# The third token tile of a gather in four blocks of partitions, added by one full-size product

### Which function is being tuned?

```python
h = jnp.concatenate([meta, x], axis=1)              # 16 + 256 tokens
for l in range(2):
    m = conformer_conv(h, ...) if l == 0 else diff_attention(h, ...)
    h = layernorm(ALPHA * h + m)
    # two experts of the best group of four, weights c
    f = sum_e c[e] * ((silu(h @ w1[e]) * (h @ w3[e])) @ w2[e])
    h = layernorm(ALPHA * h + f)
return h[:, 16:]
```

### What does the change do?

In the first layer the 16 tokens of the third tile are moved from PSUM into a new buffer of 256 columns, one quarter of the 1024 columns at the head of each of four blocks of 32 partitions; GpSimd fills the rest of it with zeros. The 0/1 matrices for it are four tiles of 32 columns, which together make one matrix of 128 x 128: one full product adds the 16 tokens to all four quarters of the item's rows. To place the tokens' positions in the four blocks, four small products copy them ahead of the first gather, and VectorE adds a large number where a partition is not of a block. The positions of the full tiles lie behind those of the blocks. One warm-up product ahead of the first gather is left out in the first layer.

```diff
+    block, within = np.arange(P)[:, None] // SLOTS, np.arange(P)[:, None] % SLOTS
+    put("other_block", np.tile(((block != np.arange(QUARTERS)[None]) | (within >= META)) * 1.0e6, (1, 2)))
...
-        pick = view(1152, 3, SLOTS)
-        peq = view(1248, 6, SLOTS)
+        BLOCKS = QUARTERS
+        peq, pick = view(384, BLOCKS + 2, SLOTS), view(576, BLOCKS + 2, SLOTS)
+        tok_blocks = view(1184, 256)
...
-        rk, bs, pos = sm(6), sm(6), sm(6)
+        rk, bs, pos = sm(6), sm(6), sm(2 * (BLOCKS + 3), 2, BLOCKS + 3)
...
                     scale(l)
+                    pool.wait_ge(sem("picks_ready"), 1)
+                    pool.memset(tok_blocks, 0.0).then_inc(sem("tok_zero"), 1)
...
-                for j in range(TILES[l]):
-                    rows = min(P, TOKENS[l] - j * P)
+                for j in range(2):
                     for q in range(QUARTERS):
-                        last = pe.matmul(ps[SLOTS * q:SLOTS * (q + 1), 2, 0:256], pick[0:rows, j, :],
-                                         tok[0:rows, j, q * 256:(q + 1) * 256], start=(j == 0), stop=(j == TILES[l] - 1),
+                        last = pe.matmul(ps[SLOTS * q:SLOTS * (q + 1), 2, 0:256], pick[:, BLOCKS + j, :],
+                                         tok[:, j, q * 256:(q + 1) * 256], start=(j == 0), stop=(j == TILES[l] - 1),
                                          skip_group_check=True)
+                if l == 0:
+                    last = pe.matmul(ps[:, 2, 0:256], pick[:, 0:BLOCKS, :].rearrange("p q s -> p (q s)"), tok_blocks,
+                                     start=False, stop=True, skip_group_check=True)
                 last.then_inc(sem(f"xg_ready{l}"), 1)
...
-                pe.wait_ge(sem("tok_ready"), 6 if l == 0 else 10)
+                pe.wait_ge(sem("tok_ready"), 6 + QUARTERS if l == 0 else 14)
                 tokens(0, 0)
-                keep_warm(2, 2 if l == 0 else 1)
+                if l == 0:
+                    keep_warm(2, 1)
+                    pe.wait_ge(sem("picks_ready"), 2)
+                    for q in range(BLOCKS):
+                        last = pe.matmul(ps[SLOTS * q:SLOTS * (q + 1), 7, 128:130], ident[0:META, 0:SLOTS],
+                                         pos[0:META, :, BLOCKS + 2], start=True, stop=True, skip_group_check=True)
+                    last.then_inc(sem("ranks_ready"), 1)
+                else:
+                    keep_warm(2, 1)
                 gather(l, 0, True)
...
+                act.wait_ge(sem("tok_zero"), 2)
+                for q in range(QUARTERS):
+                    move(tok_blocks[SLOTS * q:SLOTS * q + META, :],
+                         ps[0:META, 4 + q // 2, (q % 2) * 256:(q % 2 + 1) * 256]).then_inc(sem("tok_ready"), 1)
                 weight_exps(l)
...
                 if l == 0:
-                    step(dve.tensor_tensor(pos2, pos2, cst("far").rearrange("p (c n) -> p c n", c=2), ALU.add))
+                    dve.tensor_tensor(pos2, pos2, cst("far").rearrange("p (c n) -> p c n", c=2), ALU.add).then_inc(sem("picks_ready"), 1)
+                    dve.wait_ge(sem("picks_ready"), 2)
+                    dve.wait_ge(sem("ranks_ready"), 2)
+                    step(dve.tensor_tensor(pos[:, :, 0:BLOCKS], ps[:, 7, 128:130].unsqueeze(2).broadcast_to([P, 2, BLOCKS]),
+                                           cst("other_block").rearrange("p (c q) -> p c q", c=2), ALU.add))
                 pick_item(l, 0, True)
...
             def pick_item(l, g, first):
-                n = TILES[l]
+                lo, hi = (0, BLOCKS)[l], BLOCKS + 2
+                n, last = hi - lo, BLOCKS + TILES[l]
...
-                for c in range(2):
-                    ins = dve.tensor_tensor(eq[:, c], cst("slot").unsqueeze(1).broadcast_to([P, n, SLOTS]),
-                                            pos2[:, c, 0:n].unsqueeze(2).broadcast_to([P, n, SLOTS]), ALU.is_equal)
+                for c, eq in enumerate((pick, peq)):
+                    ins = dve.tensor_tensor(eq[:, lo:hi, :], cst("slot").unsqueeze(1).broadcast_to([P, n, SLOTS]),
+                                            pos[:, c, lo:hi].unsqueeze(2).broadcast_to([P, n, SLOTS]), ALU.is_equal)
...
-                dve.tensor_tensor(pick[:, 0:n, :], eq[:, 0], eq[:, 1], ALU.add).then_inc(sem(f"pick_ready{l}"), 1)
-                dve.tensor_scalar(pos2[:, :, 0:n], pos2[:, :, 0:n], -float(SLOTS), None, ALU.add).then_inc(sem(f"pos_next{l}"), 1)
+                dve.tensor_tensor(pick[:, lo:hi, :], pick[:, lo:hi, :], peq[:, lo:hi, :], ALU.add).then_inc(sem(f"pick_ready{l}"), 1)
+                dve.tensor_scalar(pos[:, :, lo:last], pos[:, :, lo:last], -float(SLOTS), None, ALU.add).then_inc(sem(f"pos_next{l}"), 1)
```

More of the change, by code:

```diff
@@ L722, in route @@
                 n = TILES[l]
-                pe.wait_ge(sem("picks_ready"), (1, 3)[l])
+                pe.wait_ge(sem("picks_ready"), (1, 4)[l])
                 pe.matmul(ps[:, 6, 0:16 * n], cst("ones"), Asum[:, 0:n, :], start=True, stop=True).then_inc(sem("totals_ready"), 1)
@@ L1044, in _ @@
             project_rows(1, 1, range(6, HEADS))
-            pe.wait_ge(sem("picks_ready"), 2)
+            pe.wait_ge(sem("picks_ready"), 3)
             pe.matmul(ps[:, 6, 0:16], cst("ones"), Asum[:, 0:1, :], start=True, stop=True).then_inc(sem("totals_ready"), 1)
@@ L1569, in post_and_route @@
                 made_ahead = begin(dve.tensor_tensor(ahead, ahead, items16, ALU.mult))
-                dve.wait_ge(sem("ranks_ready"), l + 1)
+                dve.wait_ge(sem("ranks_ready"), (1, 3)[l])
                 pr, pb = prod4(PROD4, (2, n, 16)), prod4(PROD, (2, n, 16))
-                rk2, bs2, pos2 = (t.rearrange("p (c n) -> p c n", c=2)[:, :, 0:n] for t in (rk, bs, pos))
+                rk2, bs2 = (t.rearrange("p (c n) -> p c n", c=2)[:, :, 0:n] for t in (rk, bs))
+                pos2 = pos[:, :, BLOCKS:BLOCKS + n]
                 for c in range(2):
@@ L1639, in pick_item @@
                     dve.wait_ge(sem(f"pos_next{l}"), g)
-                eq = peq[:, 0:2 * n, :].rearrange("p (c n) s -> p c n s", c=2)
-                pos2 = pos.rearrange("p (c n) -> p c n", c=2)
-                for c in range(2):
-                    ins = dve.tensor_tensor(eq[:, c], cst("slot").unsqueeze(1).broadcast_to([P, n, SLOTS]),
-                                            pos2[:, c, 0:n].unsqueeze(2).broadcast_to([P, n, SLOTS]), ALU.is_equal)
+                for c, eq in enumerate((pick, peq)):
+                    ins = dve.tensor_tensor(eq[:, lo:hi, :], cst("slot").unsqueeze(1).broadcast_to([P, n, SLOTS]),
+                                            pos[:, c, lo:hi].unsqueeze(2).broadcast_to([P, n, SLOTS]), ALU.is_equal)
                 ins.then_inc(sem(f"peq_ready{l}"), 1)
                 dve.wait_ge(sem(f"peq_ready{l}"), g + 1)
-                dve.tensor_tensor(pick[:, 0:n, :], eq[:, 0], eq[:, 1], ALU.add).then_inc(sem(f"pick_ready{l}"), 1)
-                dve.tensor_scalar(pos2[:, :, 0:n], pos2[:, :, 0:n], -float(SLOTS), None, ALU.add).then_inc(sem(f"pos_next{l}"), 1)
+                dve.tensor_tensor(pick[:, lo:hi, :], pick[:, lo:hi, :], peq[:, lo:hi, :], ALU.add).then_inc(sem(f"pick_ready{l}"), 1)
+                dve.tensor_scalar(pos[:, :, lo:last], pos[:, :, lo:last], -float(SLOTS), None, ALU.add).then_inc(sem(f"pos_next{l}"), 1)
             def move_gathered(l, g, first):
```

### Where does the old version spend its time?

One profiled execution on the slowest core, in us unless ns is written; L12 is line 12 of the kernel. 1 busy time (PEld: TensorE's weight loads), 2 busy tenths in 40 slices (PEclk: granted clock), 3 DMA queues, 4 the chain that ended last, 5 costly groups with the idle time before them and its releaser, 6 DMA issues.

```text
span 736.4 us, 18845 instructions
## 1 busy us (share of the span) xinstructions
PE 677.8 (92%) x7535; PEld 422.1 (57%) x7536; DVE 298.1 (40%) x933; ACT 206.3 (28%) x546; POOL 26.9 (4%) x35
## 2 busy tenths in 40 slices
PE   6999789979999999997699999999998999999995
PEld 5888458754555555553338747856554555555551
DVE  0899931266222212221063403777248312212226
ACT  1643141152222212220051001477421222222211
POOL 3100000030000000000210000000000000000011
PEclk9999999989999999998799999999997999999999
DMA  9999331502799799999799900000109965926944
GB/s 300 305 398 408 156 143 46 204 37 108 275 399 416 290 416 378 360 361 360 272 368 389 365 0 1 1 1 1 58 4 390 413 257 225 412 106 225 414 158 163
DMA packets 62342, 176.42 MB, mean 240 GB/s; under 512 B 3336, under 2 KB 17425, under 8 KB 62305
## 3 DMA queue, kind: packets, MB, share of 16 engines
q1 hardware_dynamic: 52720, 158.41, 56.6%
q0 software_dynamic: 2992, 10.36, 4.0%
q10 hardware_dynamic: 6593, 7.15, 2.9%
HBM read 164.11 MB, written 11.80 MB: 239 GB/s over the span
## 4 chain that ended last, share of the span: by engine, by line
PE 71%; DMA 17%; DVE 6%; issue 3%; ACT 2%; POOL 1%; SPq 0%; DVEq 0%; ACTq 0%; POOLq 0%
PE ps L767 15%; DMA ring<-in_moe_w 14%; PE ps L781 8%; PE ps L562 8%; PE ps L741 5%; PE ps L685 4%; PE ps L915 4%; PE ps L891 4%; PE ps L982 3%; PE ps L829 3%; PE ps L657 2%; PE ps L668 2%; DMA ring<-in_conv_w_pw 2%; PE ps L950 1%; DVE work L1665 1%
## 5 line engine op out<-in xcount | busy, mean ns | idle before, releaser
L767 PE MATMUL ps<-ring,work 128*32 128x256 f32 x2816 | 164.9, 386 | 16.9 <-DMA ring<-in_moe_w 10.6
L767 PEld LDWEIGHTS ps<-ring,work 128*32 128x32 f32 x2816 | 95.1, 111 | 79.5 <-issue 24.9
L1075 ACT ACTIVATE work<-ps 128x256 f32<-128x256 f32 (+6 forms) x148 | 53.3, 374 | 233.4 <-PE ps L781 81.1
L1663 DVE TENSOR_TENSOR work<-work,ps 128x128 f32<-128x128 f32 x44 | 12.6, 287 | 219.6 <-ACT work L1182 202.0
L781 PE MATMUL ps<-ring,work 128*32 128x256 f32 x1408 | 85.1, 382 | 4.7
L741 PE MATMUL ps<-tok,work 128*32 128x256 f32 (+1 forms) x968 | 66.6, 390 | 0.7 <-issue 0.4
L1396 DVE SCALAR_TENSOR_TENSOR work<-work,wdw 128x272 f32<-128x272 f32 x150 | 65.1, 498 | 1.0
L781 PEld LDWEIGHTS ps<-ring,work 128*32 128x32 f32 x1408 | 41.2, 109 | 35.8 <-DVE work L1665 13.1
L562 PE MATMUL ps<-xT,ring 128*128 128x272 f32 x256 | 59.3, 393 | 1.4 <-DMA ring<-in_conv_w_pw 1.3
L562 PEld LDWEIGHTS ps<-xT,ring 128*128 128x128 f32 x256 | 48.4, 190 | 11.7 <-DVE xT L1373 1.3
L741 PEld LDWEIGHTS ps<-tok,work 128*32 128x32 f32 (+1 forms) x968 | 29.9, 111 | 31.0 <-issue 14.4
(11 more groups left out here) (280 smaller groups left out, 737.2 us busy)
## 6 DMA issues: line engine op xcount, KB each, us to landing
ring<-in_moe_w SPq DMA_DIRECT2D x120, 1024.0 KB, 11.6
ring<-in_conv_w_pw SPq DMA_DIRECT2D x12, 1024.0 KB, 12.7
ybuf<-work ACTq DMA_DIRECT2D x42, 128.0 KB
ybuf<-const POOLq DMA_DIRECT2D x2, 2560.0 KB, 13.3
ring<-in_kv_w_k SPq DMA_DIRECT2D x4, 1024.0 KB, 18.4
ring<-in_kv_w_v SPq DMA_DIRECT2D x4, 1024.0 KB, 11.4
ring<-in_attn_w_q SPq DMA_DIRECT2D x4, 1024.0 KB, 10.8
ring<-in_attn_w_o SPq DMA_DIRECT2D x4, 1024.0 KB, 10.8
```

Of the source, the lines that this page charges most:

```text
L767: last = pe.matmul(h_halves[SLOTS * q:SLOTS * (q + 1)], xTg[:, k, :], w13[:, :, k, q * P:(q + 1) * P], start=(k == 0), stop=(k == NC_ - 1) ...
L1075: return act.activation(dst, src, ACT.Copy)
```

### What were the times without the change?

| what | value |
|---|---|
| time, median of 3 runs | 741.79 us (740.31 to 746.12) |
| profiled execution's own time | 738.29 us |
| its span in the trace | 736.4 us |
| TensorE busy | 677.8 us (92%) |
| VectorE busy | 298.1 us (40%) |
| ScalarE busy | 206.3 us (28%) |
| 176 to 253 us: TensorE busy, DMA share | 74.33 of 77.00 us, 0.87 |
| 253 to 358 us: TensorE busy, DMA share | 90.65 of 105.00 us, 0.98 |

### Faster or slower?

Run time stayed within half a per cent, up by 0.44%.

The changed kernel takes 743.95 us (median of 20 runs, 741.72 to 751.73), the kernel before 743.16 us beside it (20 runs, 738.75 to 747.89). The ratio of the two is 1.0044, with a 95% interval of 1.0024 to 1.0064: slower by 0.44%, or 3.3 us (1.8 to 4.8). This loss is small against the spread: the two medians lie 0.8 us apart and the two means 1.5 (744.6 and 743.1). The profiled execution's own time is 745.52 us, its span 743.5 us, 7.1 us more than the one before, whose execution of 738.29 us was one of the shorter ones; the two executions do not differ by the change alone, as will be seen.

A forecast was written before the change was run, and what follows sets the result against it. TensorE paces the first mixture to about 254 us, then weight transfers do. The first gather 1.9 us later, less 0.3 us gained, makes 1.6 us; it predicted 743.4 us, range 739.5 to 748.

The forecast's parts named there:

- the sum: Whole change: first gather 1.9 us later, less 0.3 us gained in ten items, makes 1.6 us later.
- The limits of the stretch: First mixture: TensorE sets the pace to about 254 us, an item each 7.45 us; then weight transfers follow one another.
- The swap in the gather: About ten items: eight quarter instructions out, 0.48 us; one 256-column full product in, 0.45 us; about 0.3 us gained overall.
- The strongest way to the slower side: Full product drains quarters and loads weights, 0.6 us an item, ten times, about 749.4 us; chance of slower 0.09.
- The chain ahead of the first gather: Before the first mixture's first gather: added steps bring it to 169.9 us instead of 167.95, 1.9 us later.
- the four moves: ScalarE, after its last token moves at 164.7: four more, 0.35 us each, hold TensorE's next product to 166.1.
- from the small products to the gather: Eight small instructions 0.5 us at most, VectorE step 0.2, comparisons and sum 1.1; from 168.2 to the gather at 169.9.
- the token product and the warm-up product: TensorE ahead of the first gather, after ScalarE's moves: about 1 us each, ending at 168.2 us.

The follow-up runs named there:

- the changed kernel with the warmed routing: The changed kernel plus four warm-up products of 128 x 512 in the first mixture's routing; 1.0021 of the kernel before.

### Why the time came out near the prediction, and what it left out

The time of 743.95 us lies by the 743.4 predicted, in part by luck: the 1.6 us of the sum were added to the median of three runs, 741.79, and twenty runs gave 743.16. The ratio, 1.0044, is 3.3 us (1.8 to 4.8), about twice the sum, while the medians differ by 0.8 us only.

The main cause of the loss is the late start of the first mixture. The first gather waits for positions in the four blocks; these wait for four small copying products, which TensorE issues behind ScalarE's four added moves, the token product and a warm-up product. At a granted clock of 1.00 this chain puts the first gather 1.8 us later (16.88 us after the first product of the turned logits instead of 15.07, in traces whose clock fell and came back alike). On top of it comes TensorE's clock: two new waits, 2.13 us for the moves and 1.42 us for the first pick, leave TensorE without work where its clock is low or just won back. In the changed kernel's trace the clock stays at 0.50 until 182.5 us, VectorE waits 4.37 us for the copies instead of 1.34, and the first expert product comes 28.9 us after the first product of the turned logits, instead of 20.7.

Both parts show in the runs that were not profiled, as the mean granted clock of each is on record. Mean times at equal clocks (executions in brackets; the kernel before from all runs beside the experiments, the changed one from both of its series):

| mean granted clock | kernel before, us | changed kernel, us |
|---|---|---|
| 0.955 to 0.959 | 744.5 (13) | 746.9 (9) |
| 0.960 to 0.964 | 743.4 (20) | 744.4 (6) |
| 0.965 to 0.969 | 741.2 (24) | 743.0 (9) |

At an equal clock the change costs 1.0 to 2.4 us, about what the sum gave. The rest goes with a lower clock: its mean is 0.964 in the kernel before, 0.962 and 0.957 in the two series of the changed kernel. As 0.010 is worth 3.3 us in the kernel before (first row to last), an estimate of the clock's part is 0.7 to 2.3 us. Filling the first wait with one product whose result nobody reads raised the mean clock from 0.957 to 0.966 and brought the changed kernel from 1.0070 to 1.0018 of the time before, in runs side by side.

Point by point:

- The limits of the stretch were read rightly. TensorE sets the pace of the first ten items, and a delay at the start moves the last run of transfers: 261.87 us instead of 254.06.
- The swap in the gather was mis-sized. The prediction gave 0.48 us removed against 0.45 added, 0.3 us in ten items; an item went from 7.45 to 7.37 us, 0.8 in ten. The 16 quarter instructions take 0.86 us and the full product 0.63, longer than the 0.45 predicted for it, but the turning product behind it falls from 0.27 to 0.12. The step from quarter products to a full one costs its 0.15 to 0.2 us once in either kernel; it only moved ahead of the full product. The Trainium skill, page "TensorEngine Tiling (Array Packing)", section "Key Properties", says that changing the tiling mode drains the engine; the trace agrees, with these numbers. The strongest way to the slower side, 0.6 us of draining and loading weights in each item, did not happen; no row had shown the 0.6.
- The chain ahead of the first gather was priced well for a clock of 1.00: 1.9 us predicted, 1.8 measured with the first wait filled. Its pieces also fit: the four moves took 1.55 us (1.4 expected), and from the small products to the gather 1.66 us passed in the same trace (1.7 expected). Filled kernels show one more wait, 0.5 us in the first item, for a pick that VectorE makes late.
- What the sum left out is the clock. The step that missed took durations of the kernel before over to the changed one: the token product and the warm-up product "about 1 us each". In the changed kernel's trace they took 2.08 and 1.91 us, the first gather 3.1 us where it took 1.64. The rows were those of an execution whose clock had come back at 162.7 us. The prediction made TensorE idle for 2 us, took one of two warm-up products away, and kept the clock as it was.

The split between chain and clock is not exact, and that the clock is the larger of the two is not shown. With the clock kept, two pairs of traces put the end of the first mixture 1.0 and 2.1 us later (235.3 against 234.3 us after the first product of the turned logits, where both kernels had four products that nobody reads put into the routing and the changed one had its waits filled too; 237.3 against 235.2, with the first wait filled against the kernel before). By the times of the first of these pairs the change still costs 0.40%, 3.0 us. With both waits filled the changed kernel is at 1.0011, but the intervals are wide. The four moves and their wait alone, in the kernel before with those four products in the routing and with its second warm-up product, put the first expert product 1.7 us later and cost nothing that the runs could resolve (0.9953 against 0.9957). Whether the full loss needs the missing warm-up product, the second wait or the longer chain behind it was not tried, nor were the copies placed ahead of the token product.

The Trainium skill, page "TensorE: Matmul & The Clock Gate", section "What's actually happening", says of the clock: "the default state is throttled, and activity releases the throttle". The trace agrees: 1.00 up to the first new wait, 0.50 behind it, in the changed kernel with those four products in its routing.

In the two traces of the changed kernel the first expert product comes 25.4 and 28.9 us after the first product of the turned logits, against 22.5 with the first wait filled and the clock at 1.00: 2.9 and 6.4 us, in two executions, that the lengths of the added waits do not explain.

### What carries over to other kernels?

A wait put on TensorE in a stretch where it is already thinly used can cost more than its length: look at the granted clock there, and price the work behind the wait at both levels. A product that nobody reads, put into the wait, is the cheap test of it, and here took back most of the loss. And a swap of small products for one of full size is to be judged with its neighbours, as here the cost of changing from quarters to the full array only moved.

### What did the runs show that was not expected?

Four products of 512 columns that do nothing, put into the routing of the kernel before, made it 0.43% faster, as much as the change lost.

From the end of the first mixture to the end of the kernel, where no run changed TensorE's work, the traces fall into two groups: 347.2 to 348.9 us in eight of eleven, 352.1 to 352.9 in three. The last stretch shows it. TensorE of the kernel before, and of the changed kernel with the warmed routing:

```profile
722.12 1.13 PE L621 MATMUL ps<-work 128*128 128x512 f32 x2 [0.60 <-DMA work<-ybuf,pos_i]
723.17 1.12 PE L615 MATMUL ps<-work 32*128 32x512 f32 x2
```

```profile
726.96 2.08 PE L626 MATMUL ps<-work 128*128 128x512 f32 x2 [0.84 <-DMA work<-ybuf,pos_i]
728.96 2.07 PE L620 MATMUL ps<-work 32*128 32x512 f32 x2
```

Behind a wait of about the same length for the rows of the last items the same products run at either level of the clock, and the groups lie some 4 us apart. It is a part of the spread of single times, and a reason to trust ratios of many runs more than two traces.
